# VectorE's pool differences and row scalings spread over the conv groups of a gated conv and pooling mixer

## The chip, the cores and the metric

One Trainium2 chip, all 8 cores, each with its own prompt sequence and 16 of the 128 sample sequences; the cores don't talk to one another. The metric is the device time in microseconds of the slowest core; the median of three runs before the change is 264.17 us (263.94 to 264.62). In the text PE is TensorE, DVE is VectorE, ACT is ScalarE, POOL is GpSimd and SP is SyncE.

## The reference

One layer. `x` is (8, 2048, 1024) for the prompt and (128, 4, 1024) for the sample.

```
h = rmsnorm(x, norm_g)
b, c, u, z_a, v, z_b = split(h @ w_in)          # six slices of 512 columns
y_a = b * conv3(c * u) * silu(z_a)              # causal, 3 taps, per channel
for each of 4 channel groups, window w in (2, 4, 8, 16):
    pooled = (sum of the last w rows of v) / min(position + 1, w) - v
y_b = (pooled @ pool_w, group by group) * pool_scale * silu(z_b)
y   = rmsnorm(x + concat(y_a, y_b) @ w_out, final_g)
```

Also returned: the last 2 rows of c * u and the last 15 rows of v of every sequence. For the first rows of the prompt the divisor is less than w; the sample group starts from a stored state of 2 and 15 rows.

## The kernel before

Everything is held with channels on the partitions: a block is 512 tokens of the prompt (b = 0 to 3), and the 64 sample tokens of the core (S) ride along with block 0. Tokens come as subblocks of 128 rows (gs, four to a block). `normalise(gs, q)` (L721, DVE) scales the rows of a subblock by `rx` into one of two bf16 buffers `xsb`; PE (subblocks 0 to 7 and S) or a transposing DMA on SP's queue (`flip`, L1053, subblocks 8 to 15) turns it into `hT`, one buffer for even and one for odd blocks.

Each engine has its order written out by hand; an engine takes its instructions strictly in that order, and semaphores that count completed steps (`Count`: `x.n(key)` is the count at which `key` is done) tie the engines together. Nothing is planned by a cost model. The four orders:

PE (L494 to L546), for each block: the four chunks of v (groups g = 3, 2, 1, 0), the four of zb, and then four conv groups j = 0 to 3, each of them u(j), `pool_map(b, 3 - j)`, c(j), za(j), b(j). A chunk is `project(b, kind, i)` (L401): 8 matmuls of 128x512 into one of four PSUM banks `pP`, taken in turn, so a chunk waits until the chunk four places ahead of it has been emptied. In block 0 each chunk is followed by the sample's chunk of the same kind (8 matmuls of 64 columns), and both use up a bank, so there b(0,j) waits for the bank of c(0,j). `pool_map` (L428) is one matmul that waits for `pool_diff` of its group (`d_pl`) and for the `pool_out` that emptied its bank `pW` (`d_yb`). Then come the output matmuls (`project_out_first`, `project_out`), 8 units of 8 matmuls; the first two units do 7 matmuls each (14 in all) ahead of the two that need the last conv group's `mix`. In block 0 the transposes of subblocks 4 to 7 stand between units.

DVE: `pool_diff(b, g)` (L747) is one instruction, window sum / w - v, of 128x512, for which it waits on POOL's sums (`p_sum`); in block 0 two short ones mend the first w - 1 columns. Behind it stood a copy of v's last 15 columns to the front of `v_ext` (L767), where the next block's window sums read them; ScalarE's next `take_v` waits for it (`d_vr`). `pool_out` (L769) multiplies the map's result by the scale and silu(z_b) into `mix`. `times_c` (L779) multiplies u by c and empties c's bank. `conv(b, j)` (L786) is: the second and third tap on `A` (L794, L797; ScalarE's `first_tap` wrote the first), wait for b(j) on PE, the multiplication of b into `sa` (L801), the product into `mix` (L805), and a copy of the last 2 columns of c * u (L808, not in block 3). `residual` adds an output unit to x; `out_norm` is the last scaling.

POOL: `window_sums(b, g)` (L962) is a chain of log2(w) additions through `wsb[2]`, `wsb[4]`, ... Each waits until the last `pool_diff` that reads the buffer it writes is done; so the sample's chain, ten additions, starts only behind `pool_diff(0, 0)`. `rstd` (L945) makes `rx` and `rh` out of ScalarE's sums of squares.

SP issues the loads, flips and stores in an order of its own; `flip(8..11)` stands ahead of `store_y(4)`.

Of the kernel before, what the change touches and what calls it, by code (L numbers as in the profile page):

```python
# [8 lines left out]
AF = mybir.ActivationFunctionType  # L9
# [14 lines left out]
GS_DOWN = (3, 2, 1, 0)  # L24
# [68 lines left out]
def build_program():  # L93
# [24 lines left out]
    with contextlib.ExitStack() as es:  # L118
# [6 lines left out]
        def sem(name):  # L125
            return es.enter_context(nc.semaphore(name))
# [36 lines left out]
        v_ext = sb("v_ext", [128, 4, 527])  # L163
# [54 lines left out]
        def v_new(b, g):  # L218
            return vx(b, g, 15 * unit(b), 15 * unit(b) + ntok(b))
# [55 lines left out]
        d_ev = Count(sem("d_ev"), range(4))  # L275
        d_ch = Count(sem("d_ch"), [c for c in CHUNKS if c[1] in ("c", "b")])
        d_pl = Count(sem("d_pl"), BG)
        d_vr = Count(sem("d_vr"), PB[:12])
        d_cr = Count(sem("d_cr"), PJ[:12])
        d_yb = Count(sem("d_yb"), BG)  # L280
        d_ya = Count(sem("d_ya"), BJ)
# [268 lines left out]
        def _(t):  # L550
            act = Engine(t)

            def square(kind, gs):
                m = rows(gs)
                if kind == "x":
                    act.wait_ge(*x_landed(gs))
                else:
                    act.wait_ge(d_th.sem, d_th.n((gs, 0 if gs == 16 else 1)))
                act.wait_ge(a_sq.sem, a_sq.n((kind, gs)) - 1)
                act.wait_ge(d_init.sem, d_init.n("eps"))  # L560
                if (kind, gs) == ("h", 16):
                    t.activation(out=junk[:, 0:513], in_=xh[:, 0:513], func=AF.Square, scale=1.0 / ROOT_D,
                                 accum_out=ssh[:, 16:17]).then_inc(a_sq.up(("h", 16)), 1)
                    return
                dst = ssx if kind == "x" else ssh
                t.activation(out=junk[0:m, 0:D + 1], in_=with_eps(gs), func=AF.Square, scale=1.0 / ROOT_D,  # L566
                             accum_out=dst[0:m, gs:gs + 1]).then_inc(a_sq.up((kind, gs)), 1)
# [27 lines left out]
            def evacuate(gs):  # L595
                m = rows(gs)
                act.wait_ge(pe_tr.sem, pe_tr.n(gs))
                c0 = 0 if gs == 16 else (gs % 4) * 128
                dst = hT_of(S if gs == 16 else gs // 4)
                t.activation(out=dst[:, :, c0:c0 + m], in_=pT3[:, :, 0:m],  # L600
                             func=AF.Copy).then_inc(a_ev.up(gs), 1)

            def bank_of(c):
                return pP[PLACE[c] % 4][:, 0:ntok(c[0])]

            def take_v(b, g):
                c = (b, "v", g)
                act.wait_ge(pe_ch.sem, pe_ch.n(c))
                if b == 0:
                    act.wait_ge(d_init.sem, d_init.n("halo"))  # L610
                elif b != S:
                    act.wait_ge(d_vr.sem, d_vr.n((b - 1, g)))
                t.activation(out=v_new(b, g), in_=bank_of(c), func=AF.Copy).then_inc(a_ch.up(c), 1)  # L613

            def take_zb(b, g):
                c = (b, "zb", g)
# [59 lines left out]
            for j in range(4):  # L676
                take_u(0, j)
                take_u(S, j)
                first_tap(0, j)
                first_tap(S, j)  # L680
                take_za(0, j)
                take_za(S, j)
                if j == 2:
                    square("x", 4)
                    square("x", 5)
                elif j == 3:
                    square("x", 6)
            evacuate(4)
            square("x", 7)
            evacuate(5)  # L690
# [7 lines left out]
            for b in range(1, 4):  # L698
                for g in GS_DOWN:
                    take_v(b, g)  # L700
                for g in GS_DOWN:
                    take_zb(b, g)
                    if b < 3 and g in (3, 1):
                        square("x", 4 * b + 4 + (0 if g == 3 else 1))
                for j in range(4):
                    take_u(b, j)
                    first_tap(b, j)
                    take_za(b, j)
                    if b < 3 and j < 2:
                        square("x", 4 * b + 6 + j)  # L710
                for s in range(4 if b < 3 else 3):
                    square("h", 4 * b + s)
            square_last()
# [4 lines left out]
        def _(t):  # L718
# [28 lines left out]
            def pool_diff(b, g):  # L747
                w = WINDOWS[g]
                u = unit(b)
                dve.wait_ge(p_sum.sem, p_sum.n((b, g)))  # L750
                first = t.scalar_tensor_tensor(
                    out=pooled_of(b, g)[:, :], in0=wsb[w][:, 15 * u:15 * u + ntok(b)], scalar=1.0 / w,
                    in1=v_new(b, g), op0=ALU.mult, op1=ALU.subtract)
                if b != 0:
                    first.then_inc(d_pl.up((b, g)), 1)
                else:
                    first.then_inc(d_own.up(), 1)
                    dve.wait_ge(d_own.sem, d_own.n)
                    n = w - 1
                    t.tensor_tensor(out=tmpfix[:, 0:n], in0=wsb[w][:, 15:15 + n], in1=invcnt[:, 0:n],  # L760
                                    op=ALU.mult).then_inc(d_own.up(), 1)
                    dve.wait_ge(d_own.sem, d_own.n)
                    t.tensor_tensor(out=pooled[g][:, 0:n], in0=tmpfix[:, 0:n], in1=v_ext[:, g, 15:15 + n],
                                    op=ALU.subtract).then_inc(d_pl.up((b, g)), 1)
                if b < 3:
                    dve.wait_ge(d_pl.sem, d_pl.n((b, g)))
                    t.tensor_copy(out=v_ext[:, g, 0:15], in_=v_ext[:, g, 512:527]).then_inc(d_vr.up((b, g)), 1)  # L767

            def pool_out(b, g, bank, key):  # L769
                dve.wait_ge(pe_pw.sem, pe_pw.n(key))  # L770
                dve.wait_ge(a_ch.sem, a_ch.n((b, "zb", g)))
                dve.wait_ge(m_const, 16)
                t.scalar_tensor_tensor(out=mix_of(b)[:, 4 + g, :], in0=bank, scalar=psc[:, g:g + 1],  # L773
                                       in1=sbz_of(b, g), op0=ALU.mult, op1=ALU.mult).then_inc(d_yb.up((b, g)), 1)
# [4 lines left out]
            def times_c(b, j):  # L779
                c = (b, "c", j)  # L780
                dve.wait_ge(pe_ch.sem, pe_ch.n(c))
                dve.wait_ge(a_ch.sem, a_ch.n((b, "u", j)))
                t.tensor_tensor(out=cu_new(b, j), in0=bank_of(c), in1=cu_new(b, j),  # L783
                                op=ALU.mult).then_inc(d_ch.up(c), 1)
# [87 lines left out]
            normalise(16, 0)  # L872
            dve.wait_ge(m_const, 16)
            t.tensor_copy(out=cu_ext_s[:, :, 0:2 * NS], in_=sc).then_inc(d_sc.up("in"), 1)
            for g in GS_DOWN:
                pool_diff(0, g)
            for j in range(4):
                pool_out(0, 3 - j, pW[:, :], (0, 3 - j))
                times_c(0, j)
                times_c(S, j)  # L880
                conv(0, j)
                conv(S, j)
                if j == 2:
                    for g in GS_DOWN:
                        pool_diff(S, g)
# [18 lines left out]
            out_norm(3)  # L904
            out_norm_sample()
            for b in range(1, 4):
                for g in GS_DOWN:
                    pool_diff(b, g)
                if b < 3:
                    normalise(4 * b + 4, 1)  # L910
                for j in range(4):
                    pool_out(b, 3 - j, pW[:, :], (b, 3 - j))
                    times_c(b, j)
                    conv(b, j)
                    if b < 3 and j < 3:
                        normalise(4 * b + 5 + j, j % 2)
                for s in range(4 if b < 3 else 3):
                    residual(4 * b + s, 0)
                    residual(4 * b + s, 1)
                    if s > 0:  # L920
                        out_norm(4 * b + s - 1)
                if b < 3:
                    out_norm(4 * b + 3)
# [10 lines left out]
        def _(t):  # L934
# [10 lines left out]
            def rstd(kind, gs):  # L945
                m = rows(gs)
                src, dst, done = (ssx, rx, p_rx) if kind == "x" else (ssh, rh, p_rh)
                pool.wait_ge(a_sq.sem, a_sq.n((kind, gs)))
                t.tensor_tensor(out=dst[0:m, gs:gs + 1], in0=src[0:m, gs:gs + 1], in1=neghalf[0:m, :],  # L949
                                op=ALU.pow).then_inc(done.up(gs), 1)  # L950
# [76 lines left out]
            for b in range(1, 4):  # L1027
                for g in GS_DOWN:
                    window_sums(b, g)
                if b < 3:  # L1030
                    for s in range(4):
                        rstd("x", 4 * b + 4 + s)
                for s in range(4 if b < 3 else 3):
                    rstd("h", 4 * b + s)
# [159 lines left out]
```

## Time and profile before

| | |
|---|---|
| median of the runs | 264.17 us (263.94 to 264.62) |
| the profiled execution | 264.83 us |
| its span, slowest core | 263.3 us (the cores: 260.4 to 263.3) |
| PE, DVE, ACT, POOL busy | 95%, 63%, 37%, 33% of the span |
| PE in the chain that ended last | 83% |
| L728 `xsb`, L821 `xt`, a mean instruction | 1278 ns, 670 ns |

The span runs from the first to the last instruction of the slowest core; times in a timeline are microseconds from its start. The time of an execution holds what lies around the span too, here 1.5 us.

### The profile page before, as it was taken

What the parts mean: (1) busy time and instruction counts of PE and PEld (TensorE: products, weight loads), DVE (VectorE), ACT (ScalarE), POOL (GpSimd) and SP (SyncE); (2) the same over time, 40 slices, a digit from 0 to 9 for tenths busy, and PEclk for the clock granted to TensorE, in tenths of its full rate; (3) what the DMA queues carried; (4) which work ended last, traced back from release to release, by engine and by line L of the source; (5) the groups of instructions that cost most, each with busy time, mean ns of one, the idle gap of its engine ahead of it and who ended that gap; (6) DMA issues with size and microseconds to landing.
All of it is one profiled execution on the core that took longest, in us unless ns stands there. A gap on an engine that the chain in (4) does not pass through costs nothing.

```text
span 263.3 us, 4361 instructions; the slowest of 8 cores (260.4 to 263.3 us)
## 1 busy us (share of the span) xinstructions
PE 250.6 (95%) x1356; PEld 117.6 (45%) x1356; DVE 165.3 (63%) x276; ACT 97.2 (37%) x182; POOL 86.1 (33%) x108
## 2 busy tenths in 40 slices
PE   6969999999999999999989999999999999999990
PEld 2334555555455444444434444444444444444450
DVE  1652475667795754878867537888657326655484
ACT  4264332325445654343113452442134332222142
POOL 1377887002000598301001687000012981000011
PEclk9979999999999999999999999999999999999999
DMA  6999999999930697111102960111103300000025
GB/s 174 235 163 162 169 167 200 202 199 208 197 117 3 224 333 206 40 42 41 40 2 120 283 238 1 40 42 40 42 40 141 143 2 0 0 2 2 0 100 218
DMA packets 18584, 30.14 MB, mean 114 GB/s; under 512 B 11073, under 2 KB 12353, under 8 KB 17794
## 3 DMA queue, kind: packets, MB, share of 16 engines
q1 hardware_dynamic: 16546, 21.09, 25.8%
q0 software_dynamic: 1872, 8.52, 20.1%
q8 instruction: 11, 0.18, 0.3%
q10 hardware_dynamic: 144, 0.26, 0.3%
q14 instruction: 11, 0.09, 0.1%
HBM read 27.05 MB, written 9.24 MB: 138 GB/s over the span
## 4 chain that ended last, share of the span: by engine, by line
PE 83%; DVE 6%; DMA 4%; issue 3%; ACT 1%; SPq 0%; POOL 0%; POOLq 0%; DVEq 0%; ACTq 0%
PE pP L424 61%; PE pP L477 9%; PE pO L477 8%; DMA xt<-xp 4%; DVE xsb L728 1%; PE pW L434 1%; DVE sa L801 1%; PE pT L397 1%; PE pO L472 1%; PE pP L375 1%; DVE A L794 1%; ACT A L653 1%; DVE mix L773 1%; DVE cu_ext L783 0%; DVE xt L851 0%
## 5 line engine op out<-in xcount | busy, mean ns | idle before, releaser
L424 PE MATMUL pP<-hT,w_in_bf 128*128 128x512 bf16 x768 | 171.8, 379 | 0.8 <-DVE hT L744 0.7
L424 PEld LDWEIGHTS pP<-hT,w_in_bf 128*128 128x128 bf16 x768 | 73.9, 98 | 87.1 <-issue 1.4
L566 ACT ACTIVATE junk<-xt 128x1025 bf16<-128x1025 f32 (+1 forms) x32 | 33.9, 1058 | 42.9 <-DVE xt L821 35.0
L949 POOL TENSOR_TENSOR rh<-ssh,neghalf 128x1 f32<-128x1 f32 x16 | 8.8, 548 | 101.3 <-ACT junk L566 100.3
L477 PE MATMUL pO<-w_out_bf,mix 128*128 128x512 bf16 (+1 forms) x136 | 30.3, 373 | 1.1 <-DVE mix L805 1.1
L653 ACT ACTIVATE A<-cu_ext,consts_sb 128x512 f32<-128x512 f32 x16 | 11.5, 722 | 52.4 <-DVE cu_ext L783 50.0
L949 POOL TENSOR_TENSOR rx<-ssx,neghalf 128x1 f32<-128x1 f32 (+1 forms) x17 | 10.5, 620 | 62.3 <-ACT junk L566 62.2
L477 PE MATMUL pP<-w_out_bf,mix 128*128 128x512 bf16 (+1 forms) x128 | 28.4, 372 | 0.0
L989 POOL TENSOR_TENSOR s2buf<-v_ext 128x526 f32<-128x526 f32 (+3 forms) x16 | 23.0, 1435 | 1.8
L851 DVE SCALAR_TENSOR_TENSOR xt<-xt,rh,fgb 128x1024 f32<-128x1024 f32 x15 | 20.7, 1379 | 3.6 <-POOL rh L949 3.6
L794 DVE SCALAR_TENSOR_TENSOR A<-cu_ext,consts_sb,A 128x512 f32<-128x512 f32 x16 | 12.0, 752 | 14.9 <-ACT A L653 14.9
L477 PEld LDWEIGHTS pO<-w_out_bf,mix 128*128 128x128 bf16 x136 | 13.0, 98 | 16.2 <-issue 2.0
L477 PEld LDWEIGHTS pP<-w_out_bf,mix 128*128 128x128 bf16 x128 | 12.4, 98 | 13.8
L629 ACT ACTIVATE cu_ext<-pP 128x512 f32<-128x512 f32 x16 | 9.5, 595 | 22.8 <-PE pP L424 22.8
L728 DVE SCALAR_TENSOR_TENSOR xsb<-xt,rx,gb 128x1024 bf16<-128x1024 f32 (+1 forms) x13 | 16.5, 1278 | 1.6 <-POOL rx L949 1.6
L989 POOL TENSOR_TENSOR s4buf<-s2buf 128x524 f32<-128x524 f32 (+5 forms) x15 | 16.0, 1065 | 2.1
L821 DVE TENSOR_TENSOR xt<-pO,xt 128x512 f32<-128x512 f32 (+1 forms) x17 | 11.1, 670 | 7.6 <-PE pO L477 7.6
L821 DVE TENSOR_TENSOR xt<-pP,xt 128x512 f32<-128x512 f32 (+1 forms) x16 | 10.7, 671 | 8.0 <-PE pP L477 8.0
L620 ACT ACTIVATE sbz<-pP 128x512 f32<-128x512 f32 x16 | 9.6, 597 | 14.7 <-PE pP L424 14.3
L613 ACT ACTIVATE v_ext<-pP 128x512 f32<-128x512 f32 x16 | 9.5, 595 | 14.3 <-PE pP L424 14.3
L783 DVE TENSOR_TENSOR cu_ext<-pP,cu_ext 128x512 f32<-128x512 f32 x16 | 11.0, 684 | 5.8 <-PE pP L424 5.7
L797 DVE SCALAR_TENSOR_TENSOR A<-cu_ext,consts_sb,A 128x512 f32<-128x512 f32 x16 | 12.0, 751 | 2.0 <-DVE A L794 0.5
(98 smaller groups left out, 197.6 us busy)
## 6 DMA issues: line engine op xcount, KB each, us to landing
xt<-xp SPq DMA_DIRECT2D x16, 512.0 KB, 5.7
yp<-xt SPq DMA_DIRECT2D x15, 512.0 KB, 2.8
w_in_bf<-w_in POOLq DMA_DIRECT2D x4, 1024.0 KB, 26.5
w_out_bf<-w_out POOLq DMA_DIRECT2D x2, 1024.0 KB, 35.2
w_in_bf<-w_in POOLq DMA_DIRECT2D x4, 256.0 KB, 8.7
w_in_bf<-w_in POOLq DMA_DIRECT2D x2, 512.0 KB, 11.4
fgb<-fg SPq DMA_DIRECT2D x1, 512.0 KB, 31.2
v_ext_s<-sp SPq DMA_DIRECT2D x1, 480.0 KB, 15.1
```

The costliest lines, as they stand in the source:

```text
L424: ins = t.matmul(bank[:, 0:n], lhsT=w_in[:, off + kc * width:off + kc * width + 128], rhs=hT_of(b)[:, kc, 0:n], start=(kc == 0), stop=(kc ...
L477: ins = t.matmul(out_bank(gs, h)[0:m, 0:n], lhsT=mix_of(b)[:, kc, c0:c0 + m], rhs=w_out[:, side, kc, lo:lo + n], start=(i == 0), stop=(i = ...
L566: t.activation(out=junk[0:m, 0:D + 1], in_=with_eps(gs), func=AF.Square, scale=1.0 / ROOT_D, accum_out=dst[0:m, gs:gs + 1]).then_inc(a_sq. ...
L653: t.activation(out=A_of(b, j), in_=cu(b, j, 0, ntok(b)), func=AF.Copy, scale=cw[:, 3 * j:3 * j + 1]).then_inc(a_t1.up((b, j)), 1)
L728: t.scalar_tensor_tensor(out=xsb[q][0:m, :], in0=xtile(gs)[0:m, :], scalar=rx[0:m, gs:gs + 1], in1=gb[0:m, :], op0=ALU.mult, op1=ALU.mult) ...
L783: t.tensor_tensor(out=cu_new(b, j), in0=bank_of(c), in1=cu_new(b, j), op=ALU.mult).then_inc(d_ch.up(c), 1)
L794: t.scalar_tensor_tensor(out=A, in0=cu(b, j, u, u + n), scalar=cw[:, 3 * j + 1:3 * j + 2], in1=A, op0=ALU.mult, op1=ALU.add).then_inc(d_ow ...
L797: t.scalar_tensor_tensor(out=A, in0=cu(b, j, 2 * u, 2 * u + n), scalar=cw[:, 3 * j + 2:3 * j + 3], in1=A, op0=ALU.mult, op1=ALU.add).then_ ...
L821: t.tensor_tensor(out=x, in0=out_bank(gs, h)[0:m, 0:cs.stop - cs.start], in1=x, op=ALU.add).then_inc(d_th.up((gs, h)), 1)
L851: t.scalar_tensor_tensor(out=xtile(gs)[0:m, :], in0=xtile(gs)[0:m, :], scalar=rh[0:m, gs:gs + 1], in1=fgb[0:m, :], op0=ALU.mult, op1=ALU.m ...
L949: t.tensor_tensor(out=dst[0:m, gs:gs + 1], in0=src[0:m, gs:gs + 1], in1=neghalf[0:m, :], op=ALU.pow).then_inc(done.up(gs), 1)
L989: ins = t.tensor_tensor(out=wsb[ww][:, lo:hi], in0=in0, in1=in1, op=ALU.add)
```

## The change

DVE's order: of the four pool differences of a block only that of g = 3 stays ahead of the conv groups; the others each follow `conv(b, j)`. `times_c` comes ahead of `pool_out`. The scalings of the next block's rows (`normalise`) stand behind the first pool difference (as before, the fourth pool difference), behind groups 0 and 2, and behind the first two residuals, where three of them stood behind groups 0, 1 and 2. The copies of v's tail, one for each group on DVE, become one per block on ScalarE, for which `take_v` of the next block waits. POOL makes two of a block's four `rstd` between the window sums. PE's and SP's orders are as before.

```diff
-        d_vr = Count(sem("d_vr"), PB[:12])
+        a_vr = Count(sem("a_vr"), range(3))
...
                 elif b != S:
-                    act.wait_ge(d_vr.sem, d_vr.n((b - 1, g)))
+                    act.wait_ge(a_vr.sem, a_vr.n(b - 1))
                 t.activation(out=v_new(b, g), in_=bank_of(c), func=AF.Copy).then_inc(a_ch.up(c), 1)
+
+            def keep_v_tail(b):
+
+                act.wait_ge(d_pl.sem, d_pl.n((b, 0)))
+                t.activation(out=v_ext[:, :, 0:15], in_=v_ext[:, :, 512:527], func=AF.Copy).then_inc(a_vr.up(b), 1)
...
                     square("x", 6)
+            keep_v_tail(0)
             evacuate(4)
...
                     if b < 3 and j < 2:
                         square("x", 4 * b + 6 + j)
+                if b < 3:
+                    keep_v_tail(b)
                 for s in range(4 if b < 3 else 3):
                     square("h", 4 * b + s)
...
-                if b < 3:
-                    dve.wait_ge(d_pl.sem, d_pl.n((b, g)))
-                    t.tensor_copy(out=v_ext[:, g, 0:15], in_=v_ext[:, g, 512:527]).then_inc(d_vr.up((b, g)), 1)
...
-            for g in GS_DOWN:
-                pool_diff(0, g)
+            pool_diff(0, 3)
             for j in range(4):
-                pool_out(0, 3 - j, pW[:, :], (0, 3 - j))
                 times_c(0, j)
                 times_c(S, j)
+                pool_out(0, 3 - j, pW[:, :], (0, 3 - j))
                 conv(0, j)
                 conv(S, j)
+                if j < 3:
+                    pool_diff(0, 2 - j)
                 if j == 2:
                     for g in GS_DOWN:
                         pool_diff(S, g)
...
             for b in range(1, 4):
-                for g in GS_DOWN:
-                    pool_diff(b, g)
+                pool_diff(b, 3)
                 if b < 3:
                     normalise(4 * b + 4, 1)
                 for j in range(4):
+                    times_c(b, j)
                     pool_out(b, 3 - j, pW[:, :], (b, 3 - j))
-                    times_c(b, j)
                     conv(b, j)
-                    if b < 3 and j < 3:
-                        normalise(4 * b + 5 + j, j % 2)
+                    if j < 3:
+                        pool_diff(b, 2 - j)
+                    if b < 3 and j in (0, 2):
+                        normalise(4 * b + 5 + j // 2, j // 2)
                 for s in range(4 if b < 3 else 3):
                     residual(4 * b + s, 0)
                     residual(4 * b + s, 1)
+                    if b < 3 and s == 0:
+                        normalise(4 * b + 7, 0)
                     if s > 0:
                         out_norm(4 * b + s - 1)
...
                 for g in GS_DOWN:
                     window_sums(b, g)
+                    if b < 3 and g >= 2:
+                        rstd("x", 4 * b + 7 - g)
                 if b < 3:
-                    for s in range(4):
+                    for s in (2, 3):
                         rstd("x", 4 * b + 4 + s)
```

## Rows read from the trace of the kernel before

**Rows 1.** The page's first part: busy time, share of the span, instructions of each engine.
```profile
PE 250.6 (95%) x1356; PEld 117.6 (45%) x1356; DVE 165.3 (63%) x276; ACT 97.2 (37%) x182; POOL 86.1 (33%) x108
```

**Rows 2.** Who PE waited for: us in total, times, longest.
```profile
PE pT L397 <- DVE xsb L728: 0.3, 1, 0.3
```

**Rows 3.** Timeline, end of block 1: start, us, engine, instruction, idle before it.
```profile
132.91 0.69 DVE L805 TENSOR_TENSOR mix<-A,sa 128x512 bf16<-128x512 f32 x1
...
133.75 0.59 PE L477 MATMUL pO<-w_out_bf,mix 128*128 128x512 bf16 x2 [1.10 <-DVE mix L805]
```

**Rows 4.** PE's timeline, block 3, groups 1 and 2.
```profile
223.53 7.07 PE L424 MATMUL pP<-hT,w_in_bf 128*128 128x512 bf16 x32
230.44 0.38 PE L434 MATMUL pW<-pooled,pw_bf 128*128 128x512 bf16 x1
```

**Rows 5.** DVE's timeline, two rows of block 2 and one of block 3.
```profile
167.99 0.68 DVE L801 TENSOR_TENSOR sa<-pP,sa 128x512 f32<-128x512 f32 x1
...
169.46 1.28 DVE L728 SCALAR_TENSOR_TENSOR xsb<-xt,rx,gb 128x1024 bf16<-128x1024 f32 x1
...
229.05 0.69 DVE L801 TENSOR_TENSOR sa<-pP,sa 128x512 f32<-128x512 f32 x1 [0.18 <-PE pP L424]
```

**Rows 6.** PE's timeline, block 0, from the end of b(0,0) to the map.
```profile
44.55 0.40 PE L424 MATMUL pP<-hT_s,w_in_bf 128*128 128x64 bf16 x8
44.78 1.89 PE L424 MATMUL pP<-hT,w_in_bf 128*128 128x512 bf16 x8
...
46.74 0.38 PE L434 MATMUL pW<-pooled,pw_bf 128*128 128x512 bf16 x1
```

**Rows 7.** DVE's timeline, block 0, pool differences and conv group 0.
```profile
32.88 0.82 DVE L760 TENSOR_TENSOR tmpfix<-s8buf,invcnt 128x7 f32<-128x7 f32 x1
...
37.06 0.69 DVE L751 SCALAR_TENSOR_TENSOR pooled<-s2buf,v_ext 128x512 bf16<-128x512 f32 x1
...
38.12 0.16 DVE L763 TENSOR_TENSOR pooled<-tmpfix,v_ext 128x1 bf16<-128x1 f32 x1
...
40.97 0.69 DVE L783 TENSOR_TENSOR cu_ext<-pP,cu_ext 128x512 f32<-128x512 f32 x1 [0.96 <-PE pP L424]
...
42.65 0.75 DVE L794 SCALAR_TENSOR_TENSOR A<-cu_ext,consts_sb,A 128x512 f32<-128x512 f32 x1 [0.85 <-ACT A L653]
43.50 0.75 DVE L797 SCALAR_TENSOR_TENSOR A<-cu_ext,consts_sb,A 128x512 f32<-128x512 f32 x1
44.89 0.69 DVE L801 TENSOR_TENSOR sa<-pP,sa 128x512 f32<-128x512 f32 x1 [0.64 <-PE pP L424]
...
47.41 0.74 DVE L773 SCALAR_TENSOR_TENSOR mix<-pW,consts_sb,sbz 128x512 bf16<-128x512 f32 x1
```

**Rows 8.** POOL's timeline, the sample's window sums (four of ten).
```profile
38.50 0.80 POOL L989 TENSOR_TENSOR s2buf<-v_ext_s 128x288 f32<-128x288 f32 x1 [0.88 <-DVE pooled L763]
...
42.77 0.80 POOL L989 TENSOR_TENSOR s8buf<-s4buf 128x64 f32<-128x64 f32 x1
43.72 0.78 POOL L989 TENSOR_TENSOR s2buf<-v_ext_s 128x96 f32<-128x96 f32 x1
...
45.10 0.32 POOL L989 TENSOR_TENSOR s2buf<-v_ext_s 128x64 f32<-128x64 f32 x1
```

**Rows 9.** The transposing transfers to `hT` (L1059, eight), issue to landing.
```profile
DMA to landing us min/median/max: 2.7/2.8/4.3
```

**Rows 10.** Windows: length, busy of PE, PEld, DVE, ACT, POOL, clock, DMA share, GB/s.
```profile
14.00:15.00 1.00, 0.06 (x1) 0.00 (x0) 0.23 (x1) 1.00 (x2) 0.90 (x2) 1.00 1.19 191
...
16.00:17.00 1.00, 0.72 (x6) 0.45 (x6) 0.81 (x3) 0.60 (x1) 1.00 (x2) 0.74 0.96 108
17.00:18.00 1.00, 1.00 (x4) 0.43 (x3) 1.00 (x2) 0.00 (x0) 1.00 (x3) 0.50 0.74 125
...
19.00:20.00 1.00, 0.35 (x4) 0.09 (x1) 0.42 (x1) 0.97 (x2) 0.00 (x0) 0.55 1.02 138
...
134.00:136.00 2.00, 2.00 (x11) 0.94 (x10) 1.29 (x2) 0.33 (x1) 0.00 (x0) 1.00 0.03 8
```

## The prediction, made before the result

> **What bounds the kernel now.** I read the busy times first: PE is busy 250.6 us of a span of 263.3 us, DVE 63%, the others under 40% [rows 1]. The reader is to see that any time PE waits is time on the clock, and that idle DVE time is worth nothing by itself. Second, who PE waited for: behind the start-up there are two waits. One is 0.3 us at the end of block 0, a transpose that waits for DVE's row scaling (`normalise(4, 1)`) [rows 2]. The other is 1.10 us at the end of block 1, where PE has done 14 output matmuls and stands until DVE's last `mix` is written at 132.91 + 0.69 = 133.60; PE starts 0.15 us later [rows 3]. DVE is late in block 1 because four pool differences, the row scalings and `pool_out` all stand ahead of the conv work. Blocks 2 and 3 have no wait on PE at all. So 1.4 us is all that a better order of DVE's work can give, and every release that the new order makes later than PE wants it is a loss. Third, I read PE's and DVE's timelines at the places where one waits for the other's semaphore.
>
> **The step that decides: `pool_map` against the spread `pool_diff`.** PE's order is not changed: b(j), then u(j+1), then `pool_map(b, 2-j)`, then c(j+1). The map waits for `pool_diff(b, 2-j)`. Before, all four differences were done ahead of the groups. Now `pool_diff(b, 2-j)` stands behind `conv(b, j)` on DVE, and `conv` holds the multiplication by b(j), so it can't start before b(j) is out of PE. Between the end of b(j) and the map PE has one chunk, u(j+1).
>
> Blocks 1 and 2: a run of 32 matmuls starts at 223.53 and the next map at 230.44 [rows 4]; so a chunk of 8 is 6.91 / 4 = 1.73 us, and b(3,1) ends at 228.71. DVE's multiplication starts 229.05, 0.34 us later. From that start to the instruction behind the copy of cu's tail is 169.46 - 167.99 = 1.47 us [rows 5], and a pool difference is 0.69 us (the row at 37.06 in [rows 7]). With 0.15 us for the release [rows 3] the map can start 0.34 + 1.47 + 0.69 + 0.15 = 2.65 us after the end of b(j). PE gets there after 1.73. That is a stall of 0.92 us, three times a block (j = 0, 1, 2): 2.76 us in each. In block 3 there is no copy of the tail (0.07 us), so 0.85 us and 2.55 us. No slack carries over: each stall moves b(j+1) by its own length, and DVE waits for b(j+1) again. Sum of blocks 1 to 3: 8.07 us.
>
> Block 0: b(0,j) ends where the sample's b starts, 44.55, and the map starts at 46.74, so PE wants it after 2.19 us, of which the first 0.23 are the sample's b [rows 6]. DVE starts the multiplication at 44.89 and is through `conv(0, j)` and `conv(S, j)` at 47.41. `pool_diff` of block 0 is three instructions: in the last group they run from 37.06 to 38.12 + 0.16 = 38.28, 1.22 us [rows 7]. The middle one took 0.16 us there, and 0.82 us in another group with 7 columns, while GpSimd was at its window sums; in the new places GpSimd has nothing to do (its next sums wait for the last of these differences), so I take 1.22 and keep 1.88 as the upper end. So 0.34 + 2.52 + 1.22 + 0.15 = 4.23 us, less 2.19, a stall of 2.04 us (2.70 by the other end), three times: 6.1 us (8.1).
>
> The Trainium skill, page SBUF — State Buffer, section "SBUF: two separate sides", says that DVE and GpSimd contend for one pair of ports as for a lock, and that a DVE instruction with two SBUF inputs waits out a GpSimd one that reads SBUF. By it the 0.82 us goes with its cause; without it the sum would be 2.0 us higher.
>
> **The sample's window sums.** `window_sums(S, 3)` on GpSimd writes the buffer that `pool_diff(0, 0)` reads, and waits for it. GpSimd started 38.50, 0.22 us after that difference, and ran a chain of ten sums to 45.10 + 0.32 = 45.42: 7.14 us, all under DVE's other work [rows 8]. Now `pool_diff(0, 0)` comes at the end of group 2, and the next four instructions of DVE are the sample's differences, which wait for that chain. Behind them on DVE stands `times_c(0, 3)`, which empties the bank that b(0,3) needs. Two of the ten, over 64 and 96 columns, took 0.80 and 0.78 us beside DVE; 64 columns alone took 0.32, so I take 6.3 us (7.14 as the other end). From the end of `pool_diff(0, 0)`: 6.3 + 0.3 for the last difference and its release, 0.69 for `times_c` [rows 7], 0.15 for PE: 7.44. PE arrives at b(0,3) after 0.15 + 0.22 (the map) + c and za, each with the sample's, at 2.19 - 0.23 = 1.96 a pair, = 4.29. Stall 3.15 us (4.0). Then `times_c` to the multiplication takes 42.65 - 40.97 = 1.68, plus 43.50 - 42.65 = 0.85 and 0.75 for two taps, 3.3 us [rows 7]; b(0,3) can be multiplied 0.69 + 0.15 + 1.73 + 0.34 = 2.9 us after it. So the end of block 0 is 0.3 to 0.4 us later against PE than now (I take 0.3), and the 0.3 us wait of [rows 2] grows to 0.6. Block 0: 6.1 + 3.15 + 0.3 = 9.6 us.
>
> **The rest.** `times_c` ahead of `pool_out`: the 0.74 us of `pool_out` [rows 7] goes into the time in which DVE waits for ScalarE's first tap; PE can't be reached by it while b(j) is the later one, so 0 (it is what would help in block 1). In block 1 the 1.10 us at the end goes: behind the last b PE has 3.0 us of output matmuls, and DVE is through after 0.34 + 1.47 + 0.15 = 2.0. -1.10 us. The copies of v's tail leave DVE (12 of 0.17 to 0.83 us) and three go to ScalarE, late in a block, with ScalarE idle there: between 0 and 0.3 us, taken as 0. The `rstd` that now stand between window sums delay the later sums by 0.55 us each; their differences are due some 6 us later, so 0. The fourth scaling of each block comes after two residuals: PE is out of b at E, the residuals end at about E + 5.1, the scaling (1.28 us) at E + 6.3, the transposing transfer lands 2.7 to 4.3 us later [rows 9], at E + 10.6 at most. SP issues it ahead of the block's stores, as before. The next v starts at E + 14, so 3 us of cover; 0, and a microsecond or so if a store is in the way.
>
> Sum of waits: 8.07 - 1.10 + 9.6 = 16.6 us. On the profiled execution, 264.83 us (span 263.3 and 1.5 around it), that is 281.4; on the median of 264.17 it is 280.8.
>
> **The clock.** At 14 to 15 us PE was busy 0.06 us in 1.00, and then the granted clock went from 1.00 to 0.50 (1.2 instead of 2.4 GHz) from about 16.5 us to 19.9 us. The stall of 1.10 us in block 1 left it at 1.00 [rows 10]. Three stalls of 2.0 us and one of 3.15 us, all in block 0, are longer than what came before that fall. A fall is some 3.4 us at half speed, 1.7 us lost. I take two on the slowest core, the one of 3.15 us and one of the three others: 3.4 us. From none (0) to one at each (6.8 us) is the range. Forecast: 280.8 + 3.4 = 284.2 us.
>
> The Trainium skill, page TensorE: Matmul & The Clock Gate, section "Part 1: The HAM clock gate", has the gate fall to 1.2 GHz when PE was idle and rise again with sustained work; the trace agrees (0.50 at 17 to 18 us).
>
> **The rivals.**
> (a) The clock stays at 1.00 through all stalls: 280.8 us. For it: on this core one stall of 1.10 us did nothing; against: the fall at 16.5 us. Chance 0.28.
> (b) A fall at each of the four long stalls, and the upper ends (0.66 x 3 and 0.8 us): 280.8 + 6.8 + 2.8 = 290.4. The time is that of the slowest of eight cores, which speaks for it. 0.12.
> (c) The stalls of block 0 are nearly covered, because GpSimd's chain runs faster and the sample's part of conv is overlapped; only blocks 1 to 3 and half of block 0 remain: about 264.2 + 7 + 5 = 276. Nothing in the timelines speaks for it but that they are one core's. 0.07.
> (d) The other side: the new order frees DVE and costs PE nothing; the 1.10 and 0.3 us go and the time is 262.8. It holds if `pool_diff(b, 2-j)` is done within 1.73 us of the end of b(j). By the rows DVE needs 2.65 us, 4.23 us in block 0; it would take that conv's last two operations could run ahead of b(j), which they can't. 0.03.
> (e) The forecast, one to three falls, 282 to 288: 0.50.
>
> **The numbers.** Range: (e), (a) and a part of (b) hold 0.83: 279.5 to 289. A change under 0.3% (0.8 us) can't be told from none. Faster 0.02 and same 0.01, both from (d); slower 0.97.
>
> **What would show it.** Right: PE idle before its `pW` map (L434) three times in each block, waits of about 0.9 us in blocks 1 to 3 on DVE's `pooled`, about 2.0 us in block 0; one wait of about 3 us of PE in front of b(0,3), on DVE's `cu_ext`; DVE's `pooledS` waiting several us for GpSimd; no wait of 1.1 us at the end of block 1; granted clock of 0.50 somewhere in block 0. Wrong: `pW` without idle time ahead of it, or a time under 279 with those waits there.

## The result and the profile after

The changed kernel takes 283.35 us (281.44 to 283.67, 4 runs) against 264.34 us; the ratio is 1.0705, with a 95% interval of 1.0655 to 1.0755. That is 19.0 us slower; 284.2 had been forecast.

The page of the changed kernel, first and second part (the second in 40 slices of 7.05 us):

```profile
span 282.1 us, 4305 instructions; the slowest of 8 cores (278.0 to 282.1 us)
...
PE 253.8 (90%) x1331; PEld 118.7 (42%) x1356; DVE 158.6 (56%) x264; ACT 99.0 (35%) x185; POOL 80.9 (29%) x108
...
PE   7989996977599999988899999888999999988991
...
PEclk9999998899879999999999999999999999999998
```

PE does the same matmuls, and is now busy 90% instead of 95% [rows 1]. Behind the start-up, the slices with an 8 or less lie where the conv groups of a block are. But for the last slice, behind PE's work, the clock's row has its 8s and the 7 in block 0. (25 of PE's records are missing from this trace, so some groups show 7 or 31 matmuls. A group whose first matmul is missing starts too late in it and waits too long.)

Whom PE waited for in the changed kernel, the first three lines:

```profile
PE pW L434 <- DVE pooled L759: 7.5, 9, 0.9
PE pW L434 <- DVE pooled L771: 5.9, 3, 2.0
PE pP L424 <- DVE cu_ext_s L788: 3.3, 1, 3.3
```

Nine waits and three waits of one `pW` map each (L434) and one of a projection: 13 waits that the kernel before did not have. (The third line is one of those with a missing first matmul: 3.3 should be 2.9, as shown below.) Its own wait of 1.10 us at the end of block 1 [rows 3] is gone.

PE's timeline in block 0, then in block 1 (start, us, instruction, idle before it):

```profile
43.99 0.40 PE L424 MATMUL pP<-hT_s,w_in_bf 128*128 128x64 bf16 x8
46.37 0.38 PE L434 MATMUL pW<-pooled,pw_bf 128*128 128x512 bf16 x1 [1.98 <-DVE pooled L771]
...
58.23 0.38 PE L434 MATMUL pW<-pooled,pw_bf 128*128 128x512 bf16 x1 [1.98 <-DVE pooled L771]
...
68.49 0.38 PE L434 MATMUL pW<-pooled,pw_bf 128*128 128x512 bf16 x1 [1.97 <-DVE pooled L771]
...
72.39 0.40 PE L424 MATMUL pP<-hT_s,w_in_bf 128*128 128x64 bf16 x8
76.12 3.19 PE L424 MATMUL pP<-hT,w_in_bf 128*128 128x512 bf16 x7 [3.33 <-DVE cu_ext_s L788]
...
121.95 0.38 PE L434 MATMUL pW<-pooled,pw_bf 128*128 128x512 bf16 x1 [0.86 <-DVE pooled L759]
...
130.09 0.38 PE L434 MATMUL pW<-pooled,pw_bf 128*128 128x512 bf16 x1 [0.86 <-DVE pooled L759]
```

The idle time in brackets is less than the delay, since the last matmul of a group is drawn with its whole length. The distance of two maps is the better measure: 130.09 - 121.95 = 8.14 us in block 1, where it was 6.91 + 0.22 = 7.13 [rows 4]; a group costs 1.01 us more. In block 0, 68.49 - 58.23 = 10.26 against 54.80 - 46.74 = 8.06 before: 2.20 us more. The second map of that pair, in the kernel before:

```profile
54.80 0.38 PE L434 MATMUL pW<-pooled,pw_bf 128*128 128x512 bf16 x1
```

The row at 76.12 has 7 of the 8 matmuls of b(0,3). Core 7, with all eight, shows the wait as it is:

```profile
70.40 0.40 PE L424 MATMUL pP<-hT_s,w_in_bf 128*128 128x64 bf16 x8
73.74 1.89 PE L424 MATMUL pP<-hT,w_in_bf 128*128 128x512 bf16 x8 [2.94 <-DVE cu_ext_s L788]
```

There PE starts 0.15 us after `times_c(0, 3)` has ended (73.59), and so it does on each of the six cores that have the first matmul. On the profiled core `times_c(0, 3)` ended at 75.59, so b(0,3) began at about 75.74.

DVE's timeline, first ahead of the map at 121.95, then around the sample's differences; and the first and last of GpSimd's ten sums:

```profile
119.53 0.69 DVE L806 TENSOR_TENSOR sa<-pP,sa 128x512 f32<-128x512 f32 x1 [0.21 <-PE pP L424]
120.33 0.69 DVE L810 TENSOR_TENSOR mix<-A,sa 128x512 bf16<-128x512 f32 x1
120.94 0.16 DVE L813 COPY cu_ext<-cu_ext 128x2 f32<-128x2 f32 x1
121.00 0.68 DVE L759 SCALAR_TENSOR_TENSOR pooled<-s8buf,v_ext 128x512 bf16<-128x512 f32 x1
...
67.81 0.16 DVE L768 TENSOR_TENSOR tmpfix<-s2buf,invcnt 128x1 f32<-128x1 f32 x1
68.07 0.16 DVE L771 TENSOR_TENSOR pooled<-tmpfix,v_ext 128x1 bf16<-128x1 f32 x1
71.42 0.23 DVE L759 SCALAR_TENSOR_TENSOR pooledS<-s16buf,v_ext_s 128x64 bf16<-128x64 f32 x1 [3.19 <-POOL s16buf L998]
...
74.73 0.22 DVE L759 SCALAR_TENSOR_TENSOR pooledS<-s2buf,v_ext_s 128x64 bf16<-128x64 f32 x1 [0.28 <-POOL s2buf L998]
74.90 0.69 DVE L788 TENSOR_TENSOR cu_ext<-pP,cu_ext 128x512 f32<-128x512 f32 x1
...
68.45 0.80 POOL L998 TENSOR_TENSOR s2buf<-v_ext_s 128x288 f32<-128x288 f32 x1 [34.73 <-DVE pooled L771]
...
74.26 0.36 POOL L998 TENSOR_TENSOR s2buf<-v_ext_s 128x64 f32<-128x64 f32 x1
```

The multiplication by b waits for PE, and the difference that PE's next map needs comes 1.47 us later, the very distance of [rows 5]. The lower rows show DVE doing four differences of 0.2 us within 6.7 us, each behind a sum of GpSimd's, and only then `times_c`, which empties the bank that b(0,3) waits for. GpSimd idled 34.73 us ahead of that chain; before, it began 30 us earlier [rows 8].

Where the time lies, core by core: I measured two stretches of each core's PE timeline, from the first projection matmul to the first of block 1 ("block 0"), and from there to the last matmul ("blocks 1 to 3"). They leave out the start-up, which differs between cores by up to 4 us (the first projection matmul starts at 16.4 to 20.8 us). Worked out from the timelines of the profiled executions, mean of eight cores (lowest and highest), all kernels of this study:

| kernel | block 0, us | blocks 1 to 3, us | median of the runs |
|---|---|---|---|
| before | 67.66 (67.13 to 68.47) | 169.81 (169.79 to 169.83) | 264.34 |
| the change | 78.77 (77.22 to 80.69) | 177.53 (177.52 to 177.54) | 283.35 |
| e1_diff_ahead_of_conv | 78.94 (77.93 to 80.50) | 168.53 (168.53 to 168.54) | 276.94 |
| e2_sample_diffs_late | 75.56 (73.82 to 77.12) | 177.53 (177.51 to 177.62) | 280.72 |
| e3_pe_kept_busy | 77.34 (76.58 to 78.05) | 177.66 (177.66 to 177.68) | 282.31 |
| e4_map_after_c | 74.84 (74.40 to 75.15) | 168.54 (168.53 to 168.54) | 271.26 |
| e5_swap_alone | 67.67 (66.81 to 68.98) | 168.69 (168.68 to 168.70) | 263.79 |
| e6_tail_alone | 67.54 (66.64 to 68.83) | 169.08 (169.06 to 169.09) | 263.97 |
| e7_swap_and_scaling | 67.34 (66.65 to 68.16) | 168.69 (168.68 to 168.70) | 262.98 |
| e8_map_after_c_late | 69.32 (68.50 to 70.01) | 168.54 (168.53 to 168.54) | 265.06 |

The kernel before had a median of 264.38 us beside e1 to e4 and of 265.31 us beside e5 to e8. Blocks 1 to 3 are the same to 0.04 us on all cores of a kernel (0.11 us in e2); block 0 varies by 0.8 to 3.5 us, with waits for the weights' transfers and with the clock. The change costs 7.72 us in blocks 1 to 3 and 11.1 us in block 0.

### The profile page after: what moved, and what is told of

The parts are those of the page before. It is cut to its first block, busy times and chain, and to the rows that moved or that the text cites. A ratio compares the mean times of both kernels' runs of the same rounds, so it can differ in the third digit from the quotient of the medians.

```text
span 282.1 us, 4305 instructions; the slowest of 8 cores (278.0 to 282.1 us)
## 1 busy us (share of the span) xinstructions
PE 253.8 (90%) x1331; PEld 118.7 (42%) x1356; DVE 158.6 (56%) x264; ACT 99.0 (35%) x185; POOL 80.9 (29%) x108
## 4 chain that ended last, share of the span: by engine, by line
PE 70%; DMA 10%; DVE 8%; issue 6%; POOL 3%; SPq 1%; ACT 0%; DVEq 0%; POOLq 0%; ACTq 0%
PE pP L424 49%; PE pO L477 10%; PE pP L477 8%; DMA w_in_bf<-w_in 7%; DMA xt<-xp 3%; DVE pooled L759 3%; DVE sa L806 2%; PE pW L434 2%; POOL s2buf L998 1%; DVE xt L826 1%; PE pO L472 1%; POOL s4buf L998 1%; PE pT L397 0%; SPq L1062 0%; DVEq L90 0%
## 5 line engine op out<-in xcount | busy, mean ns | idle before, releaser
L788 DVE TENSOR_TENSOR cu_ext<-pP,cu_ext 128x512 f32<-128x512 f32 x16 | 11.1, 692 | 52.3 <-PE pP L424 52.3
L477 PE MATMUL pO<-w_out_bf,mix 128*128 128x512 bf16 (+1 forms) x135 | 31.1, 382 | 0.1
L958 POOL TENSOR_TENSOR rx<-ssx,neghalf 128x1 f32<-128x1 f32 (+1 forms) x17 | 9.8, 577 | 41.1 <-ACT junk L566 41.1
L736 DVE SCALAR_TENSOR_TENSOR xsb<-xt,rx,gb 128x1024 bf16<-128x1024 f32 (+1 forms) x13 | 17.8, 1376 | 3.9 <-POOL rx L958 3.9
L434 PE MATMUL pW<-pooled,pw_bf 128*128 128x512 bf16 x16 | 6.0, 377 | 13.5 <-DVE pooled L759 7.5
L998 POOL TENSOR_TENSOR s4buf<-s2buf 128x524 f32<-128x524 f32 (+5 forms) x15 | 17.5, 1170 | 2.2
L998 POOL TENSOR_TENSOR s2buf<-v_ext 128x526 f32<-128x526 f32 (+3 forms) x16 | 17.8, 1110 | 1.3
L826 DVE TENSOR_TENSOR xt<-pO,xt 128x512 f32<-128x512 f32 (+1 forms) x17 | 11.1, 670 | 8.9 <-PE pO L477 8.9
L806 DVE TENSOR_TENSOR sa<-pP,sa 128x512 f32<-128x512 f32 x16 | 11.1, 691 | 6.5 <-PE pP L424 5.8
L799 DVE SCALAR_TENSOR_TENSOR A<-cu_ext,consts_sb,A 128x512 f32<-128x512 f32 x16 | 12.1, 753 | 4.3 <-ACT A L658 3.9
```

Source lines behind the costliest of these rows:

```text
L434: t.matmul(pW[:, :], lhsT=pw[:, g, :], rhs=pooled[g][:, :], start=True, stop=True).then_inc(pe_pw.up((b, g)), 1)
L477: ins = t.matmul(out_bank(gs, h)[0:m, 0:n], lhsT=mix_of(b)[:, kc, c0:c0 + m], rhs=w_out[:, side, kc, lo:lo + n], start=(i == 0), stop=(i = ...
L736: t.scalar_tensor_tensor(out=xsb[q][0:m, :], in0=xtile(gs)[0:m, :], scalar=rx[0:m, gs:gs + 1], in1=gb[0:m, :], op0=ALU.mult, op1=ALU.mult) ...
L799: t.scalar_tensor_tensor(out=A, in0=cu(b, j, u, u + n), scalar=cw[:, 3 * j + 1:3 * j + 2], in1=A, op0=ALU.mult, op1=ALU.add).then_inc(d_ow ...
L806: t.tensor_tensor(out=sa_of(b, j), in0=bank_of(c), in1=sa_of(b, j), op=ALU.mult).then_inc(d_ch.up(c), 1)
L826: t.tensor_tensor(out=x, in0=out_bank(gs, h)[0:m, 0:cs.stop - cs.start], in1=x, op=ALU.add).then_inc(d_th.up((gs, h)), 1)
```

## The experiments

**One: the differences ahead of the multiplication (blocks 1 to 3).** The changed kernel with

```diff
-                    conv(b, j)
                     if j < 3:
                         pool_diff(b, 2 - j)
+                    conv(b, j)
```

> The changed kernel, but in blocks 1 to 3 pool_diff(b, 2-j) stands ahead of conv(b, j) instead of behind it; block 0 as changed. Theory (PE waits for a difference that DVE can only make after b(j)): the nine waits of 0.8 to 0.9 us ahead of the map in blocks 1 to 3 (7.5 us) go, and nothing comes for them, since DVE's work between c(j) and b(j) is 0.34 + 0.61 + 0.67 + 0.69 + 0.85 + 0.67 = 3.83 us against the 3.79 after which b(j) can be multiplied anyway: 283.35 - 7.5 = 275.9 us. Rival (spreading the differences is itself what costs, because DVE then has them inside each group whatever their place): DVE is late for b(j) by the 0.69 us and PE waits elsewhere, above 280 us.

Measured: 276.94 us (275.89 to 277.70), ratio to the kernel before 1.0452 (1.0399 to 1.0505). PE's waits in this kernel, the same view as above:

```profile
PE pW L434 <- DVE pooled L771: 5.9, 3, 2.0
PE pP L424 <- DVE cu_ext_s L788: 3.0, 1, 3.0
```

The nine waits are gone, those of block 0 are left, and blocks 1 to 3 went from 177.53 to 168.53 us. DVE does the same instructions in the same groups, so it is the place behind b(j) that costs, 9.0 us in all. The time fell by 6.4 us only. In the four executions the middle core stood at 271.4 to 271.8 us and the slowest at 274.4 to 276.1 (279.1 to 280.5 and 279.9 to 282.1 in the changed kernel): the lowest mean clock of a core was 0.968 to 0.977, and in the profiled execution the slowest core had that clock. That core lost its clock three times, at 16 to 19, 50 to 53 and 77 to 84 us, while the other seven did so once. Its first projection matmul started at 20.1 us, where that of the changed kernel's slowest core started at 17.6; these 2.5 us are what is missing from the 9.0 in the profiled execution. Why such cores were more frequent here was not settled.

**Two: the sample's differences later.** The changed kernel with

```diff
-                if j == 2:
+                if j == 3:
                     for g in GS_DOWN:
                         pool_diff(S, g)
```

> The changed kernel, but the sample's four pool differences stand behind conv group 3 of block 0 instead of behind group 2. Theory (DVE stands behind GpSimd's chain of sums and keeps b(0,3)'s bank full): PE's wait of 3.2 us ahead of b(0,3) goes, and with it the fall of the clock behind it on the cores that had one (1.7 to 3.2 us); the four differences cost 0.55 us at the end of block 0: 278 to 279.5 us. Rival (the wait is only moved: the chain is late for the sample's map instead): within 1 us of 283.35. A second rival (the stall goes, but the clock falls behind one of the other waits on the slowest core anyway): 280.7 us.

Measured: 280.72 us (279.52 to 281.37), ratio 1.0592 (1.0538 to 1.0646). The wait for `cu_ext_s` is not among PE's waits any more; block 0 is 75.56 us instead of 78.77. So the chain of sums behind the new order is confirmed as the cause of the long wait. The time follows the second rival, 280.7: four cores kept their clock through block 0 (73.8 to 74.9 us), the other four lost it once behind a wait of 2.0 us (75.8 to 77.1 us), and the slowest was one of these, which had lost it in the start-up too.

**Three: PE kept busy in its waits.** The changed kernel with matmuls nobody reads:

```diff
+            def fill(n):
+                for _ in range(n):
+                    t.matmul(pO[0][:, :], lhsT=w_in[:, 0:128], rhs=hT[0][:, 0, :], start=True, stop=True)
...
                 project(S, "u", j)
+                if j > 0:
+                    fill(8)
                 pool_map(0, 3 - j)
                 for kind in ("c", "za", "b"):
+                    if (kind, j) == ("b", 3):
+                        fill(12)
                     project(0, kind, j)
```

> The changed kernel with matmuls that nobody reads put into its four long waits of block 0: 8 (1.73 us at full clock) ahead of each of the maps of j = 1, 2, 3, where PE stands for 1.98 us, and 12 (2.6 us) ahead of b(0,3), where it stands for 2.9 to 3.3 us. They fit into the waits, so by the semaphores alone the time stays. Theory (the waits also cost clock, 3.4 us of my forecast): the granted clock stays at 1.00 in block 0 on all cores, and the time falls by about 3 us to 280.3 us. Rival (a fall costs nothing on the slowest core, since the next wait takes it up): 283.4 us. If matmuls at half clock lengthen the waits: above 284 us.

Measured: 282.31 us (281.64 to 283.32), ratio 1.0661 (1.0598 to 1.0724). The granted clock of all eight cores in the window of 30 to 93 us is 1.00. Two windows of the changed kernel (length, busy time of PE, PEld, DVE, ACT, POOL, clock, DMA share, GB/s) and one of this one, core 5:

```profile
46.00:48.00 2.00, 1.45 (x6) 0.83 (x8) 0.12 (x1) 0.00 (x0) 0.00 (x0) 0.88 1.00 209
48.00:50.00 2.00, 2.00 (x13) 0.95 (x12) 0.54 (x1) 0.00 (x0) 0.00 (x0) 0.50 1.03 205
...
76.00:78.00 2.00, 1.88 (x5) 0.73 (x5) 1.75 (x3) 2.00 (x5) 0.00 (x0) 0.50 0.06 12
78.00:80.00 2.00, 2.00 (x14) 0.91 (x12) 0.65 (x2) 0.42 (x3) 0.55 (x1) 0.50 0.00 0
```

```profile
30.00:93.00 63.00, 61.32 (x449) 30.56 (x448) 34.28 (x77) 20.56 (x47) 13.31 (x21) 1.00 0.72 143
```

In the changed kernel's profiled execution seven of the eight cores lost their clock at least once in block 0. So idle time of PE costs clock, and busy PE keeps it: the mean block 0 is 1.4 us shorter (77.34 us), with highest 78.05 instead of 80.69. But the time fell by only 1.0 us, not 3, and the two kernels' runs overlap, so on the time of the slowest core this run alone is inconclusive. Its slowest core (280.8 us) is one whose clock fell during start-up, long before block 0's waits: the time is that of the worst of eight cores, and another core takes the place of the one that was freed.

**Four: the map one chunk later on PE.** DVE's order as changed, PE's as follows, in all blocks:

```diff
                     project(b, "u", j)
-                    pool_map(b, 3 - j)
                     for kind in ("c", "za", "b"):
                         project(b, kind, j)
+                        if kind == "c":
+                            pool_map(b, 3 - j)
```

> The changed kernel with PE's order changed and DVE's left as it is: pool_map stands behind c(j) instead of u(j) in every group, so that PE has two chunks (3.46 us; 4.15 us in block 0) instead of one between b(j) and the map. Theory: DVE needs 2.6 us (4.2 us in block 0), so all twelve waits ahead of the maps go but some 0.1 us in block 0; what stays of the change is the 3.2 us ahead of b(0,3) with its fall of the clock (1.7 to 3 us) and the gain of 1.1 us in block 1: 264.3 - 1.1 + 0.3 + 3.2 + 0.3 + 2 = 269 us. Rival (the cost lies in DVE's order, not in what PE waits for): above 275 us.

Measured: 271.26 us (270.64 to 272.15), ratio 1.0243 (1.0191 to 1.0295). The twelve waits went (168.54 us in blocks 1 to 3), so the same disease is cured from PE's side. The time is 2.3 us above the 269 expected; what was off is the rest of block 0. PE's timeline of this kernel there:

```profile
66.01 0.38 PE L434 MATMUL pW<-pooled,pw_bf 128*128 128x512 bf16 x1
66.22 1.89 PE L424 MATMUL pP<-hT,w_in_bf 128*128 128x512 bf16 x8
67.95 0.40 PE L424 MATMUL pP<-hT_s,w_in_bf 128*128 128x64 bf16 x8
73.25 3.57 PE L424 MATMUL pP<-hT,w_in_bf 128*128 128x512 bf16 x8 [4.90 <-DVE cu_ext_s L790]
```

The wait ahead of b(0,3) is 4.9 us, not 3.2. GpSimd's chain begins at `pool_diff(0, 0)`, and PE, no longer held at the map, is some 2 us further along when it does. One wait had hidden a part of the other. Behind it the eight matmuls of b(0,3) took 3.57 us instead of 1.89: half clock. And the slowest core here (270.6 us, the others 266.8 to 268.0) had lost its clock in the start-up as well.

**Five to eight: the parts of the change that gain.** e5 is the kernel before with the order of two calls exchanged:

```diff
-                    pool_out(b, 3 - j, pW[:, :], (b, 3 - j))
                     times_c(b, j)
+                    pool_out(b, 3 - j, pW[:, :], (b, 3 - j))
```

(and so in block 0). e6 is the kernel before with v's tail copied by `keep_v_tail` on ScalarE. e7 is e5 and

```diff
             for j in range(4):
+                if j == 3:
+                    normalise(4, 1)
                 times_c(0, j)
...
-            normalise(4, 1)
             normalise(5, 0)
```

e8 is the change with the edits of e2 and e4 together.

> The kernel before with one part of the change alone: times_c ahead of pool_out in all four blocks; differences, scalings, copies and sums where they were. Theory: pool_out's 0.66 us goes into the 0.97 us in which DVE waits for ScalarE's first tap, four times a block, so DVE is no longer late at the end of block 1 and the 1.10 us wait goes; nothing stands ahead of the maps. Blocks 1 to 3 take 168.5 us of PE's time as in the two kernels without those waits (before: 169.8), block 0 as before: 264.4 - 1.3 = 263.1 us. Rival (the gain of 1.3 us comes from the spread scalings or from the copies that left DVE, not from the swap): no change, 264.4 us.

> The kernel before with another part alone: v's tail copied by ScalarE once a block instead of by DVE once a group. Theory (DVE's copies stand where it waits for the window sums anyway, and the next v comes late enough): within 0.3 us of the kernel before; PE's wait of 1.1 us at the end of block 1 stays, or shrinks by the 0.2 to 0.9 us that the last copies took, since DVE starts the conv groups of block 1 that much earlier. Rival (the copy on ScalarE delays its squares or the next block's v): slower by 0.5 us or more.

> The swap, and normalise(4, 1) moved from behind the last conv group of block 0 to ahead of times_c(0, 3), all else as in the kernel before. Theory: the wait of 1.1 us at the end of block 1 goes as with the swap alone, and the transposes of block 0 find their rows ready, 0.3 us more, while DVE has 0.6 us to spare ahead of b(0,3): 262.8 us, the fastest of all kernels here. Rival (the scaling, 1.2 us ahead of times_c, delays b(0,3)'s bank): 263.5 us or more.

> The whole change, with the two things that make PE wait taken away: pool_map stands behind c(j) on PE, and the sample's differences stand behind conv group 3. Theory (these two are all that the change costs): blocks 1 to 3 take 168.5 us of PE, 1.3 less than before; block 0 takes 3 x 0.16 us more for maps that are just late and 0.5 us for the sample's differences at its end; no fall of the clock: 264.4 - 1.3 + 0.5 + 0.5 = 264.1 us. Rival (a further cost is hidden in the change, as the scalings moved late or two sums of squares between the window sums): 266 us or more.

Measured against 265.31 us: e5 263.79 us, ratio 0.9950 (0.9920 to 0.9979); e6 263.97 us, 0.9956 (0.9927 to 0.9985); e7 262.98 us, 0.9906 (0.9875 to 0.9937); e8 265.06 us, 0.9984 (0.9954 to 1.0014).

DVE's timeline of e5 in block 1, conv group 3, and PE's wait in e6 at the end of block 1:

```profile
127.60 0.69 DVE L783 TENSOR_TENSOR cu_ext<-pP,cu_ext 128x512 f32<-128x512 f32 x1 [0.45 <-PE pP L424]
128.21 0.74 DVE L773 SCALAR_TENSOR_TENSOR mix<-pW,consts_sb,sbz 128x512 bf16<-128x512 f32 x1
129.27 0.75 DVE L794 SCALAR_TENSOR_TENSOR A<-cu_ext,consts_sb,A 128x512 f32<-128x512 f32 x1 [0.31 <-ACT A L653]
...
131.06 0.69 DVE L801 TENSOR_TENSOR sa<-pP,sa 128x512 f32<-128x512 f32 x1 [0.18 <-PE pP L424]
```

```profile
131.63 0.59 PE L477 MATMUL pO<-w_out_bf,mix 128*128 128x512 bf16 x2 [0.38 <-DVE mix L810]
```

In e5 `pool_out` stands in ScalarE's time for the first tap, of which 0.31 us are left, and DVE has caught up: it waits for PE at c and at b. The 1.10 us are gone (168.69 us in blocks 1 to 3, 1.12 less). e6 shows a second way to most of them: 1.10 became 0.38, blocks 1 to 3 are 0.73 us shorter. The two gains do not add, as there is only one wait to remove; and my rival for e5, that the gain comes from the copies, is true of e6 by itself, so "the swap alone does it" is right and "only the swap does it" is not. e7 adds 0.3 us in block 0 (67.34 against 67.67), the transposes of [rows 2] no longer wait, and its median is the lowest of the study. The traces explain 1.4 us of it, the interval reaches from 1.7 to 3.3 us; where the rest comes from was not followed up.

e8 is the test of the sum: with the two causes of waits taken away the whole change costs nothing that can be measured. Block 0 is 1.7 us longer than before where 1.0 was expected: the transposes of subblock 4 wait 1.0 us instead of 0.3, since the sample's differences now stand ahead of the scaling, and the maps are 0.17 to 0.28 us late.

## Why the prediction was right, and which of its terms were off

- **The map behind `conv`, blocks 1 to 3: right, a little small.** 0.92 us a wait was forecast (0.85 in block 3), 8.07 us in all. With the waits gone in e1, these blocks take 9.0 us less: 1.0 us each. The lag (0.34 us) and the distance of 1.47 us came out to the hundredth. The term that was off is the release: 0.15 us from DVE's last `mix` to PE [rows 3], but 121.95 - 121.68 = 0.27 us from the difference to the map.
- **Block 0's maps: right.** 2.04 us forecast, 2.20 measured, and again 0.1 of it is the release. The middle instruction took 0.16 to 0.17 us in each of the three groups, the lower end: GpSimd was idle, as argued. The Trainium skill, page SBUF — State Buffer, section "SBUF: two separate sides", has DVE and GpSimd share a pair of ports as an exclusive lock; the trace agrees, with 0.16 to 0.17 us beside an idle GpSimd and 0.82 us beside its sums.
- **The sample's sums: right.** On core 7 PE's b(0,3) starts at 73.74 instead of 70.40 + 0.23 = 70.63, 3.11 us late against 3.15 forecast; the six cores with a complete record lie at 3.09 to 3.12, and the profiled one at 75.74 - 72.62 = 3.12. The chain took 74.62 - 68.23 = 6.4 us from the end of the difference, 6.3 forecast: the two sums of 0.80 and 0.78 us shrank to 0.32 and 0.43. The transposes' wait of 0.3 us grew to 0.56, as forecast, on the three cores with full clock there; on the profiled core and two more, at half clock there, it was gone.
- **The gain in block 1: right.** 1.10 forecast, 1.27 by e1. Credit was given to the swap; e6 shows that the copies would have done most of it too. The prediction put the copies at nothing. Beside the swap they add little (e1 has 168.53 us, e5 168.69), but alone they are worth 0.73 us.
- **The scalings, `rstd` and the copy on ScalarE at nothing: right** in blocks 1 to 3 (168.53 us in e1, 168.54 in e8).
- **The clock: right that it falls, the term of the sum too large.** Two falls of 3.4 us each, 3.4 us lost, were added to the slowest core. The profiled one had two, around 47.5 to 51 us and 75 to 81.7 us, the second twice as long as assumed, and its block 0 is 80.69 us against 77.22 on core 7, whose clock stayed up: 3.5 us. But e3, without any fall in block 0, gained only 1.0 us. The kernel's time is the worst of eight sums of start-up, weights and clock, and the kernel before has bad cores too: its slowest had its fall in the start-up [rows 10] and its first projection matmul at 20.0 us, where the changed kernel's slowest had it at 17.6. So what a fall costs a core is not what it adds to the time; the step that failed is adding the first to the second.

So the waits came to 7.7 + 9.9 (core 7: 77.22 - 67.31) = 17.6 us where 16.6 was forecast, and the clock to some 1.4 us where it was 3.4. The errors, of 1.0 and 2.0 us, have opposite signs, and it is luck that one took up half of the other: the total is right within 0.9 us, its parts are not.

The Trainium skill, page TensorE: Matmul & The Clock Gate, section "Part 1: The HAM clock gate", has a clock with two levels that depends on how busy PE has been; the trace agrees (0.50 and 1.00), and e3 shows it by cause: the same waits filled with useless matmuls kept 1.00 in block 0 on all cores.

## What to carry to other kernels

An instruction that another engine waits for must stand ahead of everything in its own queue that waits for that other engine; count the consumer's work between its own output and its wait (1.73 us here) against the producer's whole path (2.74 us), release included. When work is moved later, look up who has been using its early end: here GpSimd's buffers, whose chain of 6.4 us had been hidden and then stood on the path. Where cores run side by side and the slowest counts, measure a stretch inside the kernel on every core: differences of 0.1 us can be read there, while the run's time moves by 2 us.

## What the runs showed of the hardware

The clock fell behind waits of 2.0 us on half of the cores (e2) and within or behind one of 4.9 us on all eight (e4, mean clock 0.95 to 0.97 in the window of 30 to 93 us), and did not fall behind the nine waits of 0.9 us of the changed kernel. A short DVE instruction with two operands took 0.82 us beside GpSimd's sums [rows 7] and 0.16 to 0.17 us without. From the end of a DVE instruction to the start of the matmul that waited for it took 0.24 to 0.27 us for the map, and 0.15 us for b(0,3) and for the output matmul in [rows 3]; why they differ stays open.
